# Two PSUM banks for the norms' sums, a third root tile, and one bank rotation across the stages of a streaming encoder layer

### Which function is being tuned?

```python
def layer(x, hist, p):
    x = half_swiglu(x, norm_ffn1, ffn1_w_in, ffn1_w_out)       # x + 0.5 * (silu(gate) * up) @ w_out
    h = rmsnorm(x, norm_mix)
    u, q, k, v, ga, gb = jnp.split(h @ w_in, SPLITS, axis=-1)
    q = rmsnorm(q.reshape(B, S, N_HEADS, HEAD_DIM), q_norm)    # norms of heads of 64
    k = rmsnorm(k.reshape(B, S, N_KV_HEADS, HEAD_DIM), k_norm)
    ya = multiscale_pool(u, ...)                               # window means, a map, a scale
    yb = swa(q, k, v, sinks)                                   # attention over 3 chunks of 64
    x = x + (sigmoid(ga) * (ya @ w_pool_proj) + sigmoid(gb) * (yb @ w_attn_proj)) @ w_out
    return half_swiglu(x, norm_ffn2, ffn2_w_in, ffn2_w_out)
```

### Which lines change?

The norms' sums alternate between banks 6 and 7, so a group's first sum waits for the logarithm of the group before the last. The heads' roots use a new tile `rsq` and `rst[0]`, and no longer wait for all normed tiles of the last group but for those of group 3 and for the copy of X[3] to memory, whose room `rsq` takes. VectorE norms the last two tiles of group 3 before step 0 of the mixer, and the eight tiles of group 4 one by one in steps 4 to 11, where it was five before step 0 and five before step 1. The rotation of banks 0 to 5 goes on from feed-forward 1 to the mixer and from the mixer's output product to feed-forward 2, in place of a wait for the last residual at each of the two places.

```diff
@@ -215,7 +215,8 @@
     vfp, e = at("vfp", [128, 128], F32, e)
     vfs, e = at("vfs", [64, 128], F32, e)
     assert e <= x4
-    ksT, e = at("ksT", [128, 2, 2, 2, 2, 64], BF16, x4)
+    rsq, e = at("rsq", [128, GW], F32, e)
+    ksT, e = at("ksT", [128, 2, 2, 2, 2, 64], BF16, e)
     Vs, e = at("Vs", [128, 2, 2, 2, 2, 65], BF16, e)
     Vn, e = at("Vn", [64, 2, 2, 2, 65], BF16, e)
     kns, e = at("kns", [128, 2, 2, 2, 32], BF16, e)
@@ -316,18 +317,21 @@
     ffn_bank = {}
     ffn_empties = {}
     for f in (1, 2):
-        n = 0
-        ends = []
+        n = 8 * NG % 6 if f == 2 else 0
+        ends = [(XO, x) for x in range(8 * NG - 6, 8 * NG)] if f == 2 else []
+        first = n - len(ends)
         for kind, qi, a, b in ffn_steps(f):
             for half in ((0, 1) if kind == "gu" else (0,)):
                 ffn_bank[f, kind, qi, a, b, half] = n % 6
-                ffn_empties[f, kind, qi, a, b, half] = ends[n - 6] if n >= 6 else None
+                ffn_empties[f, kind, qi, a, b, half] = ends[n - 6 - first] if n - 6 >= first else None
                 ends.append((MU, f, a, b) if kind == "gu" else (RE, f, qi, a, b))
                 n += 1
+        if f == 1:
+            left, mix_from = ends[-6:], n % 6
     mix_bank = {}
     mix_empties = {}
-    n = 0
-    ends = []
+    n = 6
+    ends = left
     for kind, g, i, y in list(mixer_steps()) + [("", NG, 0, (NG - 1, c)) for c in (3, 2, 1, 0)]:
         for key, end in (((("y",) + y) if y else None, (YD,) + (y or ())),
                          ((kind, g, i), {"k": (KN, g), "v": (VC, g), "u": (UC, g, i), "q": (QN, g, i), "": None}[kind])):
@@ -336,8 +340,8 @@
             if key[0] == "v" and i == 1:
                 mix_bank[key] = mix_bank["v", g, 0]
                 continue
-            mix_bank[key] = n % 6
-            mix_empties[key] = ends[n - 6] if n >= 6 else None
+            mix_bank[key] = (n + mix_from) % 6
+            mix_empties[key] = ends[n - 6]
             ends.append(end)
             n += 1
     qk_steps = [(k, g, i) for k, g, i, _ in mixer_steps() if k in "kq"]
@@ -345,6 +349,17 @@
     main_steps = [(k, g, i) for k, g, i, _ in mixer_steps()]
     norm_at = {(k, g): NG * (k - 1) + g for k in (1, 2, 3) for g in range(NG)}
 
+    def stat_bank(k, g):
+
+        return 6 + (norm_at[k, g] + 1) % 2
+
+    def qk_bank(x):
+        return 6 + (x + 1) % 2
+
+    def qk_root(x):
+
+        return rst[0] if x % 2 else rsq
+
     def qk_done(s):
         return (KN, s[1]) if s[0] == "k" else (QN, s[1], s[2])
 
@@ -353,20 +368,21 @@
 
         def stat(k, g, kc):
             n = MN[g] if k == 3 else GW
+            bk = stat_bank(k, g)
             if k == 3:
                 pe.wait_ge(SS3, g, KC - 1)
-                if g:
-                    pe.wait_ge(LN, 3, g - 1)
+                if g >= 2:
+                    pe.wait_ge(LN, 3, g - 2)
                 else:
-                    pe.wait_ge(LN, 2, NG - 1)
-                T.matmul(ps[:, 7, 0:n], lhsT=cb[:, 0, :], rhs=sqb[:, 0:n], start=True, stop=True).then_inc(*ST(3, g, KC - 1))
+                    pe.wait_ge(PD, 39)
+                T.matmul(ps[:, bk, 0:n], lhsT=cb[:, 0, :], rhs=sqb[:, 0:n], start=True, stop=True).then_inc(*ST(3, g, KC - 1))
                 return
             t = sqx[kc] if k == 1 else sqt[kc % NSQ]
             pe.wait_ge(CO, "ones")
             pe.wait_ge(SQ, k, g, kc)
-            if kc == 0 and (k, g) != (1, 0):
-                pe.wait_ge(LN, k - (g == 0), (g - 1) % NG)
-            T.matmul(ps[:, 7, 0:n], lhsT=cb[:, 0, :], rhs=t[:, 0:n], start=(kc == 0),
+            if kc == 0 and norm_at[k, g] >= 2:
+                pe.wait_ge(LN, k - (g < 2), (g - 2) % NG)
+            T.matmul(ps[:, bk, 0:n], lhsT=cb[:, 0, :], rhs=t[:, 0:n], start=(kc == 0),
                      stop=(kc == KC - 1)).then_inc(*ST(k, g, kc))
 
         def ffn(f):
@@ -422,8 +438,8 @@
             if x >= 2:
                 pe.wait_ge(QL, *qk_steps[x - 2])
             else:
-                pe.wait_ge(LN, 2, NG - 1)
-            T.matmul(ps[:, 6 + x % 2, 0:n], lhsT=cb[:, 1, :], rhs=sqt[x % NSQ][:, 0:n], start=True,
+                pe.wait_ge(LN, 2, NG - 2 + x)
+            T.matmul(ps[:, qk_bank(x), 0:n], lhsT=cb[:, 1, :], rhs=sqt[x % NSQ][:, 0:n], start=True,
                      stop=True).then_inc(*QS(*s))
 
         def pool_map(g, c):
@@ -433,18 +449,16 @@
             pe.wait_ge(YS, g, c)
             if g == NG - 1:
                 pe.wait_ge(YS, "sample", c, 1)
-            if mix_empties["y", g, c]:
-                pe.wait_ge(*mix_empties["y", g, c])
+            pe.wait_ge(*mix_empties["y", g, c])
             T.matmul(ps[:, bk, 0:n], lhsT=Wpw[:, c, :], rhs=ya[:, c, MC0[g] - HALO:MC0[g] - HALO + n], start=True,
                      stop=True).then_inc(*YM(g, c))
 
-        pe.wait_ge(RE, 1, 3, NG - 1, KC - 1)
         for x, (kind, g, i, y) in enumerate(mixer_steps()):
             if y:
                 pool_map(*y)
             pe.wait_ge(HN, 2, g, KC - 1)
             bk = mix_bank[kind, g, i]
-            if (kind, i) != ("v", 1) and mix_empties[kind, g, i]:
+            if (kind, i) != ("v", 1):
                 pe.wait_ge(*mix_empties[kind, g, i])
             b = BM + {"k": 0, "v": 0, "u": 1 + i // 2, "q": 3 + i // 2}[kind]
             pe.wait_ge(RING[b % NSLOT], "w", b)
@@ -612,7 +626,6 @@
             mm.then_inc(*MO(x))
             if x % 8 == 2 and x > 8:
                 stat(3, x // 8 - 1, None)
-        pe.wait_ge(XO, 8 * NG - 1)
         ffn(2)
 
     def act_program():
@@ -646,7 +659,8 @@
                 act.wait_ge(QN, NG - 1, 7)
             elif i >= 2:
                 act.wait_ge(HN, k - (g < 2), (g - 2) % NG, KC - 1)
-            S.activation(out=t[:, 0:n], in_=ps[:, 7, 0:n], func=AF.Ln, bias=cv_[:, C_EPS:C_EPS + 1]).then_inc(*LN(k, g))
+            S.activation(out=t[:, 0:n], in_=ps[:, stat_bank(k, g), 0:n], func=AF.Ln,
+                         bias=cv_[:, C_EPS:C_EPS + 1]).then_inc(*LN(k, g))
             act.wait_ge(LN, k, g)
             S.activation(out=t[:, 0:n], in_=t[:, 0:n], func=AF.Exp, scale=-0.5).then_inc(*RS(k, g))
 
@@ -687,13 +701,14 @@
         def qk_rstd(s):
             x = qk_at[s]
             n = GW if s[0] == "k" else MN[s[1]]
-            t = rst[x % 2]
+            t = qk_root(x)
             act.wait_ge(QS, *s)
             if x >= 2:
                 act.wait_ge(*qk_done(qk_steps[x - 2]))
             else:
-                act.wait_ge(HN, 2, NG - 1, KC - 1)
-            S.activation(out=t[:, 0:n], in_=ps[:, 6 + x % 2, 0:n], func=AF.Ln,
+                act.wait_ge(XSP[3], "x")
+                act.wait_ge(HN, 2, 3, KC - 1)
+            S.activation(out=t[:, 0:n], in_=ps[:, qk_bank(x), 0:n], func=AF.Ln,
                          bias=cv_[:, C_EPS:C_EPS + 1]).then_inc(*QL(*s))
             act.wait_ge(QL, *s)
             S.activation(out=t[:, 0:n], in_=t[:, 0:n], func=AF.Exp, scale=-0.5).then_inc(*QR(*s))
@@ -822,7 +837,7 @@
         def qk_normed(s):
             kind, g, i = s
             bk = mix_bank[s]
-            rd = rst[qk_at[s] % 2]
+            rd = qk_root(qk_at[s])
             dve.wait_ge(QR, *s)
             if kind == "q":
                 V.scalar_tensor_tensor(out=qT[:, i, MC0[g] - HALO:MC0[g] - HALO + MN[g]], in0=ps[:, bk, 0:MN[g]],
@@ -861,10 +876,9 @@
 
         due = {}
         for x, (kind, g, i, y) in enumerate(mixer_steps()):
-            if x < 2:
-                for z in range(30 + 5 * x, 35 + 5 * x):
-                    dve.wait_ge(RE, 1, 3, z // 8, z % 8)
-                    normed(2, z // 8, z % 8)
+            for z in (30, 31) if x == 0 else (x + 28,) if 4 <= x < 12 else ():
+                dve.wait_ge(RE, 1, 3, z // 8, z % 8)
+                normed(2, z // 8, z % 8)
             if y:
                 pool_mapped(*y)
             if (kind, i) == ("v", 1):
```

### Where does the old version spend its time?

One profiled execution on the slowest core, in us unless ns is written; L12 is line 12 of the kernel. 1 busy time (PEld: TensorE's weight loads), 2 busy tenths in 40 slices (PEclk: granted clock), 3 DMA queues, 4 the chain that ended last, 5 costly groups with the idle time before them and its releaser, 6 DMA issues.

```text
span 1503.4 us, 23154 instructions; the slowest of 8 cores (1501.5 to 1503.4 us)
## 1 busy us (share of the span) xinstructions
PE 1433.7 (95%) x8282; PEld 785.4 (52%) x8282; DVE 633.5 (42%) x1191; ACT 388.1 (26%) x638; POOL 163.7 (11%) x237
## 2 busy tenths in 40 slices
PE   4788999999999988996999999999999999999999
PEld 1344555555555545553677555555555555555554
DVE  1324523512432276565566444486253262243225
ACT  3441011011011244664555322243101101100110
POOL 1001000000000006635000000153000000000000
PEclk9889999999999999998999999999999999999999
DMA  9705142042001233206011361215513204100005
GB/s 221 169 0 85 21 74 39 1 71 42 15 15 29 43 148 111 34 14 96 15 32 33 89 183 30 43 50 81 97 21 49 51 15 70 30 15 1 1 24 208
DMA packets 43727, 88.80 MB, mean 59 GB/s; under 512 B 25472, under 2 KB 27072, under 8 KB 42336
## 3 DMA queue, kind: packets, MB, share of 16 engines
q0 software_dynamic: 16464, 48.14, 20.0%
q1 hardware_dynamic: 27152, 39.18, 8.0%
HBM read 114.97 MB, written 18.38 MB: 89 GB/s over the span
## 4 chain that ended last, share of the span: by engine, by line
PE 92%; DVE 3%; ACT 2%; issue 2%; DMA 1%; POOL 0%; DVEq 0%; ACTq 0%; SPq 0%; POOLq 0%
PE ps L387 42%; PE ps L405 21%; PE ps L467 5%; PE ps L559 4%; PE ps L587 4%; PE ps L593 4%; PE ps L610 3%; DVE hT L777 2%; PE ps L570 2%; PE ps L528 1%; PE ps L492 1%; PE ps L369 1%; DMA X<-xin 1%; PE ps L454 1%; PE ps L461 1%
## 5 line engine op out<-in xcount | busy, mean ns | idle before, releaser
L387 PE MATMUL ps<-hT,ring 128*128 128x448 bf16 (+1 forms) x3520 | 662.6, 351 | 27.2 <-DVE hT L777 25.9
L387 PEld LDWEIGHTS ps<-hT,ring 128*128 128x128 bf16 x3520 | 347.3, 99 | 340.1 <-issue 44.5
L791 DVE TENSOR_TENSOR Abuf<-ps,sl 128x448 bf16<-128x448 f32 (+1 forms) x220 | 134.5, 611 | 527.3 <-PE ps L387 508.6
L405 PE MATMUL ps<-Abuf,Wo 128*128 128x448 bf16 (+1 forms) x1760 | 330.9, 347 | 0.0
L663 ACT ACTIVATE sl<-ps 128x448 bf16<-128x448 f32 (+1 forms) x220 | 117.0, 533 | 755.1 <-PE ps L387 752.7
L405 PEld LDWEIGHTS ps<-Abuf,Wo 128*128 128x128 bf16 x1760 | 172.2, 98 | 150.7
L810 DVE SCALAR_TENSOR_TENSOR X<-ps,X 128x448 f32<-128x448 f32 (+1 forms) x320 | 195.6, 611 | 118.4 <-PE ps L405 115.5
L996 POOL DMA_DIRECT2D ring<-wst x71 | 38.1, 540 | 1019.5 <-PE ps L387 764.8
L777 DVE SCALAR_TENSOR_TENSOR hT<-X,colv,rstd 128x448 bf16<-128x448 f32 (+1 forms) x120 | 85.5, 743 | 25.6 <-ACT rstd L651 25.6
L467 PE MATMUL ps<-hT,ring 128*128 128x448 bf16 (+2 forms) x480 | 93.9, 347 | 0.0
L467 PEld LDWEIGHTS ps<-hT,ring 128*128 128x128 bf16 x480 | 47.4, 99 | 38.8 <-issue 0.2
(11 more groups left out here) (100 smaller groups left out, 801.3 us busy)
## 6 DMA issues: line engine op xcount, KB each, us to landing
ring<-wst POOLq DMA_DIRECT2D x63, 512.0 KB, 6.0
Wo<-wo POOLq DMA_DIRECT2D x12, 768.0 KB, 15.0
X<-xin SPq DMA_DIRECT2D x10, 896.0 KB, 31.6
xsp<-X SPq DMA_DIRECT2D x5, 1792.0 KB, 5.7
X<-xsp SPq DMA_DIRECT2D x5, 1792.0 KB, 18.4
y_out<-X SPq DMA_DIRECT2D x6, 896.0 KB, 3.6
ring<-wst POOLq DMA_DIRECT2D x8, 384.0 KB, 6.6
Wo<-wo POOLq DMA_DIRECT2D x4, 512.0 KB, 19.1
```

Source lines behind the costliest of these rows:

```text
L387: mm = T.matmul(ps[:, bk, 0:n], lhsT=w[:, kc, 128 * half:128 * half + 128], rhs=hT[:, kc, c0s[g]:c0s[g] + n], start=(kc == 0), stop=(kc == ...
L405: mm = T.matmul(ps[:, bk, 0:n], lhsT=Wo[qi % 2][:, jj, 128 * m:128 * m + 128], rhs=Abuf[:, jj, c0s[g]:c0s[g] + n], start=(jj == 0), stop=( ...
L791: V.tensor_tensor(out=Abuf[:, j - QUARTERS[qi][0], c0s[g]:c0s[g] + n], in0=ps[:, ffn_bank[f, kind, qi, a, b, 1], 0:n], in1=slt[i % 3][:, 0:n],
```

### How long did it take before?

| what | value |
|---|---|
| median of 3 runs | 1505.53 us (1505.33 to 1677.79) |
| profiled execution: its own time, and its span | 1504.49 us, 1503.4 us |
| spans of the 8 cores | 1501.5 to 1503.4 us |
| busy: TensorE, VectorE, ScalarE, GpSimd | 95%, 42%, 26%, 11% |
| chain that ended last: share of TensorE | 92% |
| TensorE busy from 516 to 572 us, granted clock | 51.03 of 56 us, 1.00 |
| TensorE busy from 572 to 604 us, granted clock | 27.30 of 32 us, 0.95 |
| TensorE busy from 1032 to 1500 us, granted clock | 467.99 of 468 us, 1.00 |

### What was predicted before the run?

The prediction took TensorE, busy nearly the whole span, as the bound. Its terms, 4.5 + 0.9 + 2.5 + 1.5 + 0.4 = 9.8 us, gave 1495.7; it predicted 1496.0 us, 1493 to 1501 with 8 chances in 10.

### Did it help?

New time over old: 0.9961, so close to no change.

| | before | changed |
|---|---|---|
| median | 1505.53 us (1504.46 to 1506.66) | 1499.74 us (1498.77 to 1499.99) |
| ratio to before, 95% interval | | 0.9961, 0.9947 to 0.9974 |
| profiled execution: its time, and its span | 1504.49, 1503.4 us | 1499.57, 1498.5 us |
| spans of the 8 cores | 1501.5 to 1503.4 us | 1495.5 to 1498.5 us |
| busy time of TensorE | 1433.7 us | 1434.0 us |

The kernel became 5.8 us faster; the forecast was 9.5 (its terms sum to 9.8), with a range of 1493 to 1501 us. Some executions fall into a state in which half of the chip runs at a lower clock; they are left out of every median, range and ratio here.

What follows compares the result with a forecast made beforehand.

Steps and rivals of the forecast that it cites:

- the wait of 0.9 us for the last residual: Start of the mixer: with the banks kept in rotation TensorE starts the key projection at once, gaining 0.9 us.
- The four waits of 5.0 us: Last quarter of feed-forward 1: a second bank removes the norm sums' waits for the logarithm; 4.5 us counted.
- VectorE's wait for the root: Last quarter of feed-forward 1: VectorE, with little spare time per step, still waits; so 4.5 of 5.0 us counted.
- the start of the mixer: First group of the mixer: 2.5 us from a removed stall and 1.5 from the slow clock behind it.
- the third root tile and the spread norming together: Start of the mixer: they remove the longest wait for heads' sums, where ScalarE's keys' root awaits VectorE's norming; 2.5 us.
- the slow clock after the stall: Start of the mixer: sixteen matmuls take 4.06 us, the next sixteen 2.34; if this goes with the stall, 1.5 counted.
- nothing else changes: Elsewhere: waits for normed tiles inside the first feed-forward stage and pooled samples before attention follow TensorE's progress; no gain counted.
- The rival of the forecast: Mixer: VectorE's eight tiles, about 5.4 us, stall TensorE; slow clock some 10 us more; 1507 us; no chance of its own.
- The handover to feed-forward 2: Mixer to second feed-forward: the 1.2 us wait goes, but TensorE arrives about 0.8 before GpSimd's sum; 0.4 us left.

### Why the time came out as it did

**The main cause of the gain.** The change is 5.8 us faster because a norm sum no longer waits for the logarithm that empties its one bank, and the mixer no longer waits for the last residual. The last quarter of feed-forward 1 with what leads to the first key product went from 59.26 to 54.02 us. With the alternating banks alone in the kernel before, that stretch took 55.08 us and the kernel 1501.2 to 1501.6: 4.2 us are the banks'. The other 1.1 us are a difference and not a run of their own: the wait of 0.9 us for the last residual, which the rotation kept across the stages removes, stands in the trace with the banks alone and not in that of the changed kernel. The forecast had 4.5 and 0.9, from the rows of the waits. The four waits of 5.0 us cost 5.6 in the distances between norm sums, which are otherwise 1.3 us apart (4.06 once and 2.29 three times). Of these, 1.4 came back at the second norm, with a new wait of 1.1 us: there ScalarE, which loads a table for 1.28 us and then takes the root, is late with the next square. The forecast had named VectorE's wait for the root as what would limit the gain.

**The step that failed: the start of the mixer.** The forecast gave 2.5 us to the third root tile and the spread norming together, and 1.5 to the slow clock after the stall, 4.0 in all. The first group of the mixer gave 0.59. The mechanism for the root tile and its size were right: with the third root tile alone in the kernel before, the first group went from 23.97 to 19.88 us. The error was to count the spreading as part of the relief, and to write that nothing else changes. That the total still fell into the forecast range, at its slow end, is due to the width of the range: its largest term delivered 0.6 of 4.0.

Two things took most of the gain back, and mostly only together. First, counted from the start of the last quarter, TensorE starts the mixer 5.2 us earlier, but GpSimd's two clearings, 15.2 us, start only with the normed tiles of group 2, and those came 3.2 us earlier (47.49 in place of 50.71). VectorE reaches the first pooling step before GpSimd's windows are there, and stands in its queue for 3.64 us; before, it came there when they had been ready for 2 us. Second, VectorE then still has five of the eight tiles to norm between the heads on which ScalarE's roots and TensorE's banks wait. With the tiles in one go again the kernel took 1496.7 us and the first group 20.83, though VectorE still stood 3.10 us. With GpSimd's first clearing (`kT`) done earlier and the tiles still spread it took 1496.8 us and 20.34. With `kT` cleared earlier and the tiles in one go it took 1496.0 us and 19.95. So of the 3.4 us lost against that last run, late clearing alone accounts for 0.9 and the spread tiles alone for 0.4; the other 2.2 us needed both conditions. Taking either away brought most of the loss back. In the kernel before, clearing earlier changed nothing (ratio 1.0002).

**The rival of the forecast.** That VectorE's eight tiles would sit between the head norms and TensorE would stall for them was half right: that is the place and the engine. It had 1507 us, because it took the whole 5.4 us as a stall and a slow clock for 10 us more; the tiles cost about 2.6 us of the first group with GpSimd late (23.38 - 20.83) and 0.4 with it early (20.34 - 19.95), and the clock stayed at full speed.

**The slow clock.** It did go with the stall, as forecast: the granted clock over the first group was 0.93 before and 1.00 in the changed kernel, and also 1.00 with the root tile alone, where the sixteen matmuls behind the former stall took 2.39 us in place of 4.06.

**The handover to feed-forward 2.** The forecast allowed 0.4 of the 1.2, since the last norm sum waits for GpSimd; it was 0.05. TensorE started feed-forward 2 earlier, 57.82 us after the first output product of the mixer in place of 59.22, and then stood 1.19 us before that sum. GpSimd's last addition took 1.17 us in place of 1.03 and ended 0.2 later counted from the same product. The term was mis-sized by 0.35. Before, GpSimd's sum ended 0.51 us ahead of the norm sum (1030.06 and 1030.57), of which the forecast kept 0.4; in the changed kernel the norm sum followed 0.25 us behind it (1025.40 to 1025.65), and the sum itself ended those 0.2 us later.

The remaining 0.3 us, lost between the second group and the second gate, stays open; with the banks alone and with the root tile alone that stretch is already 0.2 us longer (253.86 and 253.87 in place of 253.63). In sum the stretches give 5.24 + 0.59 - 0.31 + 0.05 = 5.6 us, against 5.8 of the medians.

### What carries over to other kernels?

- When a wait upstream goes, ask which work on the other engines has a fixed length and a start that moves up less (here 15.2 us of clearing, whose start came 3.2 us earlier where TensorE came 5.2): the engine that gets earlier will meet it. List those engines' end times against the new schedule, not the old one.
- Work that is spread over the steps of an in-order queue is cheap only while the queue has room (0.4 us here); behind a stall it stands before everything urgent (2.6 us). Do it while the engine would be idle anyway, as VectorE was here before step 2.
- Measure a change of several parts stretch by stretch between the same instructions: the total of 5.8 us hid one part worth 4.1 that delivered 0.6.

### What did the runs show of the hardware?

**A normed tile gets slower beside GpSimd's additions, and not beside its clearings.** The instruction reads two tensors in SBUF, X and the root. In one go, while GpSimd only cleared (in the changed kernel with the tiles of the last group put back before steps 0 and 1), eight took 4.86 us; with the clearing moved ahead as well, so that GpSimd stood idle, they took the same 4.86:

```profile
571.59 7.69 POOL L1046 MEMSET Vb<- 128x9100 bf16 x1
...
574.22 4.86 DVE L792 SCALAR_TENSOR_TENSOR hT<-X,colv,rstd 128x448 bf16<-128x448 f32 x8 [1.12 <-ACT rstd L665]
```

With the clearing moved ahead and the tiles spread, while GpSimd added windows, single tiles took 0.82 to 1.17 us, against 0.67 for one with no addition beside it:

```profile
578.75 3.02 POOL L1062 TENSOR_TENSOR S<-S 128x333 f32<-128x333 f32 x3
...
579.98 1.07 DVE L792 SCALAR_TENSOR_TENSOR hT<-X,colv,rstd 128x448 bf16<-128x448 f32 x1
```

The three additions beside it took 3.02 us, against 2.62 to 2.63 where no tile ran beside them. It can also go the other way: in the changed kernel a tile that began 0.09 us ahead of an addition kept its 0.68 us (581.41), and the addition took 1.19 in place of 0.74. The Trainium skill, "SBUF — State Buffer", section "Who interferes with whom", has this rule: a VectorE instruction with two SBUF inputs contends with a GpSimd instruction that reads SBUF, and not with one that only writes it. The traces here agree with both halves of it: 0.82 to 1.17 us for a tile beside additions, and 4.86 us for eight whether GpSimd cleared or stood idle.

**TensorE's clock fell after one stall, and not after others of the same length or shorter.** Granted clock in the kernel before (stretch, us, busy time and count of TensorE, its loads, VectorE, ScalarE, GpSimd, then clock, DMA share, GB/s):

```profile
584.00:586.00 2.00, 0.00 (x0) 0.00 (x0) 1.05 (x3) 1.18 (x3) 0.74 (x1) 1.00 0.00 0
586.00:588.00 2.00, 1.50 (x7) 0.90 (x8) 1.34 (x3) 1.34 (x4) 1.63 (x3) 0.66 0.00 0
588.00:590.00 2.00, 2.00 (x9) 1.11 (x8) 0.55 (x1) 0.45 (x2) 0.93 (x2) 0.50 0.51 80
590.00:592.00 2.00, 2.00 (x16) 1.39 (x15) 0.91 (x2) 0.93 (x2) 0.55 (x1) 0.99 0.43 67
```

After an idle 2.55 us (583.94 to 586.50), which followed a shorter one of 1.25 us that ended at 580.36, the clock was at half, 1.2 GHz, until about 590.0, and nine matmuls fit where sixteen did. The same pair of stalls with the banks alone was followed by half speed too (sixteen matmuls in 3.82 us). In the changed kernel a stall of 1.25 us was followed by one of 1.70 us, and the clock stayed at full speed:

```profile
587.00:589.00 2.00, 0.44 (x4) 0.35 (x5) 2.00 (x4) 0.49 (x1) 1.71 (x3) 1.00 0.18 26
589.00:592.00 3.00, 2.63 (x20) 1.67 (x19) 3.00 (x6) 2.25 (x6) 1.72 (x3) 1.00 0.11 16
```

The stall of 2.57 us that the kernel before has in the last quarter of feed-forward 1, with TensorE busy on both sides, was not followed by a slow stretch either (granted clock 1.00 from 533 to 539 us). The Trainium skill, "TensorE: Matmul & The Clock Gate", section "What's actually happening", says that the clock has two levels, 1.2 and 2.4 GHz, and is set by how busy the engine has lately been. The rows agree with the two levels (0.50 and 1.00; 0.66 is the mean of a stretch that has both). Why one stall of this length was followed by half speed and the other not, no run here shows.
